# Splitting the 1024 input rows of every weight into two halves of four rows a partition, in a two-layer attention and mixture-of-experts kernel

**Trace summary.** How to read it: one execution, slowest core, us unless ns; L and a number is a source line. 1 busy time by engine, 2 the same in 40 slices (tenths; PEclk the granted TensorE clock), 3 DMA queues, 4 the chain that set the end, 5 groups by cost and what they waited for, 6 DMA issues and landing times.

```text
span 1478.6 us, 21790 instructions
## 1 busy us (share of the span) xinstructions
PE 1419.9 (96%) x9104; PEld 873.1 (59%) x9104; DVE 411.0 (28%) x1175; ACT 229.9 (16%) x478; POOL 43.8 (3%) x86
## 2 busy tenths in 40 slices
PE   6999999999999999999989999999999999999997
PEld 4446779855555555554455477896555555555453
DVE  1485522511111111111137742223111111111112
ACT  1234520200000000000023343011000000000000
POOL 0000000000000000000000000000000000000000
PEclk9999999999999999999999999999999999999999
DMA  9956886169999999999997655731999999999994
GB/s 370 382 218 271 311 345 245 58 260 428 426 427 426 428 429 428 430 428 429 423 350 278 233 218 189 277 114 60 429 427 426 428 428 428 430 427 430 427 429 204
DMA packets 62594, 509.85 MB, mean 345 GB/s; under 512 B 7872, under 2 KB 10688, under 8 KB 31808
## 3 DMA queue, kind: packets, MB, share of 16 engines
q1 hardware_dynamic: 60496, 507.83, 83.3%
q10 hardware_dynamic: 2032, 1.10, 0.2%
HBM read 507.81 MB, written 1.05 MB: 344 GB/s over the span
## 4 chain that ended last, share of the span: by engine, by line
PE 77%; DMA 17%; DVE 4%; ACT 1%; issue 1%; DVEq 0%; SPq 0%; ACTq 0%; POOLq 0%; POOL 0%
PE bank L1501 25%; DMA extra<-in_w_up_dram 16%; PE bank L1522 11%; PE bank L1317 7%; PE bank L1390 7%; PE bank L1534 6%; PE bank L1425 4%; PE bank L1406 4%; PE bank L1494 2%; PE bank L1262 2%; PE bank L1355 1%; PE bank L1270 1%; PE bank L1510 1%; PE bank L1373 1%; PE bank L1294 1%; PE bank L1344 1%
## 5 line engine op out<-in xcount | busy, mean ns | idle before, releaser
L1501 PE MATMUL bank<-ring,hT 128*64 128x256 f32 x3392 | 400.6, 390 | 13.4 <-DMA ring<-in_w_up_dram 10.7
L1501 PEld LDWEIGHTS bank<-ring,hT 128*64 128x64 f32 x3392 | 235.8, 134 | 160.5 <-DMA ring<-in_w_up_dram 16.5
L1151 DVE SCALAR_TENSOR_TENSOR work<-work,bank 128x256 f32<-128x256 f32 x64 | 26.9, 420 | 482.0 <-ACT work L840 482.0
L1522 PE MATMUL bank<-ring,work 128*64 128x512 f32 x672 | 153.4, 598 | 0.0
L1534 PE MATMUL bank<-work,hT 64*128 64x256 f32 x1024 | 127.9, 389 | 2.0 <-DVE hT L1159 2.0
L1317 PE MATMUL bank<-ring,hT 128*128 128x512 f32 (+1 forms) x320 | 128.3, 561 | 1.3 <-ACT hT L730 1.3
L1390 PE MATMUL bank<-hT,ring 128*128 128x256 f32 x512 | 117.7, 384 | 0.0
L1159 DVE COPY hT<-bank 128x512 f32<-128x512 f32 x64 | 44.2, 691 | 258.0 <-PE bank L1522 258.0
L1534 PEld LDWEIGHTS bank<-work,hT 64*128 64x128 f32 x1024 | 93.6, 186 | 37.1 <-issue 24.3
L1390 PEld LDWEIGHTS bank<-hT,ring 128*128 128x128 f32 x512 | 96.0, 192 | 12.7 <-issue 0.7
L1317 PEld LDWEIGHTS bank<-ring,hT 128*128 128x128 f32 x320 | 61.2, 193 | 66.4 <-issue 62.3
(11 more groups left out here) (173 smaller groups left out, 996.1 us busy)
## 6 DMA issues: line engine op xcount, KB each, us to landing
ring<-in_w_gate_dram SPq DMA_DIRECT2D x64, 2048.0 KB, 27.1
ring<-in_w_up_dram SPq DMA_DIRECT2D x42, 2048.0 KB, 27.9
ring<-in_w_down_dram SPq DMA_DIRECT2D x42, 2048.0 KB, 29.6
ring<-in_w_ada_dram SPq DMA_DIRECT2D x24, 2048.0 KB, 12.5
extra<-in_w_up_dram SPq DMA_DIRECT2D x22, 2048.0 KB, 29.1
extra<-in_w_down_dram SPq DMA_DIRECT2D x22, 2048.0 KB, 28.5
ring<-in_w_in_dram SPq DMA_DIRECT2D x16, 2048.0 KB, 12.0
ring<-in_w_out_dram SPq DMA_DIRECT2D x4, 2048.0 KB, 13.5
```

The costliest lines, as they stand in the source:

```text
L1501: ins = pe.matmul(dst[64 * half:64 * half + 64, g * 256:g * 256 + 256], xb[:, cc, :], wv[:, cc, :, half, :], start=(cc == 0 and g == 0), s ...
L1522: ins = pe.matmul(bank[DOWN][64 * out_half:64 * out_half + 64, :], hx[:, j, v * P + 64 * half:v * P + 64 * half + 64], wv[:, m, :, out_hal ...
```

**Starting point.**

| what | value |
|---|---|
| time, median of 3 (lowest to highest) | 1481.18 us (1480.32 to 1484.39) |
| profiled execution: its time, span of its records | 1480.32 us, 1478.6 us |
| TensorE matmul busy, weight loads busy | 1419.9 us (96%), 873.1 us (59%) |
| VectorE, ScalarE, GpSimd busy | 411.0, 229.9, 43.8 us |
| moved by DMA, mean rate | 509.85 MB in 62,594 packets, 345 GB/s |
| packets under 512 B, under 2 KB, under 8 KB | 7,872, 10,688, 31,808 |
| first expert matmul of layer 0, of layer 1 | 304.64 us, 1024.35 us |
| chain of waits in layer 0, expert after expert | one each 13.50 us until 594.88 us; from 602.32 us, DMA pieces of 39.64, 40.12 and 40.12 us with a matmul piece of 3.87 us between, to 735 us |

**Computes.**

```python
cond = jax.nn.silu(c)
for l in range(DEPTH):                                   # DEPTH = 2
    mod = (cond @ w_ada[l] + b_ada[l])[:, None, :]       # w_ada[l]: 1024 x 6144
    sh1, sc1, gt1, sh2, sc2, gt2 = jnp.split(mod, 6, axis=-1)
    h = modulate(rms_norm(x, g_mix[l]), sh1, sc1)
    x = x + gt1 * hybrid_mixer(h, w_in[l], ..., w_pa[l], w_pb[l], w_out[l], pos, row, col)
    h = modulate(rms_norm(x, g_ffn[l]), sh2, sc2)
    x = x + gt2 * grouped_moe(h, w_router, w_gate[l], w_up[l], w_down[l])
...
# hybrid_mixer: z = h @ w_in, two attentions ya and yb on its columns, then
merged = jax.nn.sigmoid(ga) * (ya @ w_pa) + jax.nn.sigmoid(gb) * (yb @ w_pb)
return merged @ w_out
...
# grouped_moe: top 2 of 32 experts for each token; w_gate, w_up: 1024 x 512, w_down: 512 x 1024 each
return (jax.nn.silu(xblk @ w_gate[e]) * (xblk @ w_up[e])) @ w_down[e]
```

**Change tried.** The rows of a weight with 1024 rows are dealt out in two halves: partition p holds rows 4p to 4p+3 and 512+4p to 512+4p+3 (chunk 4h+j is row 512h+4p+j), for w_ada, w_in, the gate and up weights, the router, and all vectors and activations that go with them. Each load of w_in is issued as two DMAs, one for each half, on the same semaphore; a gate or up tile is still one DMA. The down weights go over to four chunks of 128 rows (chunk c is rows 128c to 128c+127), with one row of 4 KB a partition in each chunk, where a partition had four adjacent rows. The moving operands of gate, up and down become contiguous, VectorE writes the gated hidden values in plain order, and stationary operands that took every eighth column (w_out, the transposes of x, the first modulation row) take every fourth. Matmuls of one small group at the start go from 16 to 8. Column transfers of the modulation rows go to 128 partitions with 4 values each, before to 64 with 8. Arithmetic and the order of loads stay.

```diff
@@ -149,6 +149,10 @@
     return items
 
 
+def transfers(it):
+    return 2 if it[0] in ("z", "gate") else 1
+
+
 def plan_slots():
 
 
@@ -161,7 +165,7 @@
 
     def take(it, s):
         before = last.get(s)
-        count[s] += 16
+        count[s] += 16 * transfers(it)
         slot[it], landing[it] = s, count[s]
         last[s] = it
         return before
@@ -350,7 +354,7 @@
         RANK, WEIGHT = 23, 13
 
         xin = work[:, 0:TT * D].rearrange("p (t d) -> p t d", t=TT)
-        fin = work[:, 4096:4096 + TT * D].rearrange("p (t n c) -> p t n c", t=TT, c=DC)
+        fin = work[:, 4096:4096 + TT * D].rearrange("p (t h n j) -> p t h n j", t=TT, h=2, j=4)
 
         ident = con[:, C_ID:C_ID + P]
         ones = con[:, C_ONE:C_ONE + P]
@@ -525,7 +529,7 @@
 
         def rows_8p(w):
 
-            return w.rearrange("(p c) n -> p c n", p=P)
+            return w.rearrange("(h p j) n -> p h j n", h=2, p=P)
 
         def rows_128c(w):
             return w.rearrange("(c p) n -> p c n", p=P)
@@ -533,10 +537,12 @@
         def expert_src(k, l, e):
             w = {"wg": w_gate, "wu": w_up, "wd": w_down}[k][l]
             w = w[e] if isinstance(e, int) else w[bass.ds(e, 1)].rearrange("a r n -> (a r) n")
-            return w.rearrange("(p c) n -> p c n", p=P)
+            return rows_128c(w) if k == "wd" else rows_8p(w)
 
         def expert_dst(k, buf):
-            return buf.rearrange("p (c n) -> p c n", c=4 if k == "wd" else DC)
+            if k == "wd":
+                return buf.rearrange("p (c n) -> p c n", c=4)
+            return buf.rearrange("p (h j n) -> p h j n", h=2, j=4)
 
         def load(eng, it):
             k = it[0]
@@ -544,36 +550,38 @@
             buf = buffer(it)
             if k == "ada":
                 l, jp, cp = ADA[it[1]]
-                src = rows_8p(w_ada[l])[:, 2 * cp:2 * cp + 2, 2 * jp * D:2 * (jp + 1) * D]
-                dst = buf.rearrange("p (c n) -> p c n", c=2)
+                src = rows_8p(w_ada[l])[:, cp // 2, 2 * (cp % 2):2 * (cp % 2) + 2, 2 * jp * D:2 * (jp + 1) * D]
+                eng.dma_start(buf.rearrange("p (c n) -> p c n", c=2), src).then_inc(landed[s], 16)
             elif k in ("z", "gate"):
                 a, n = Z_COLS[it[2]] if k == "z" else (GATE_COL + it[2] * 512, 512)
-                src = rows_8p(w_in[it[1]])[:, :, a:a + n]
-                dst = buf[:, 0:DC * n].rearrange("p (c n) -> p c n", c=DC)
+                src = rows_8p(w_in[it[1]])
+                dst = buf[:, 0:DC * n].rearrange("p (h j n) -> p h j n", h=2, j=4)
+                for half in range(2):
+                    eng.dma_start(dst[:, half], src[:, half, :, a:a + n]).then_inc(landed[s], 16)
             elif k in ("pa", "pb"):
                 src = rows_128c((w_pa if k == "pa" else w_pb)[it[1]])
-                dst = buf.rearrange("p (c n) -> p c n", c=4)
+                eng.dma_start(buf.rearrange("p (c n) -> p c n", c=4), src).then_inc(landed[s], 16)
             elif k == "out":
                 src = rows_128c(w_out[it[1]])[:, 4 * it[2]:4 * it[2] + 4, :]
-                dst = buf.rearrange("p (c n) -> p c n", c=4)
+                eng.dma_start(buf.rearrange("p (c n) -> p c n", c=4), src).then_inc(landed[s], 16)
             else:
-                src = expert_src(*it)
-                dst = expert_dst(k, buf)
-            eng.dma_start(dst, src).then_inc(landed[s], 16)
+                eng.dma_start(expert_dst(k, buf), expert_src(*it)).then_inc(landed[s], 16)
 
         small = [
             (xin[:, :, :], x[0].rearrange("(t p) d -> p t d", p=P)),
             (con[:, 0:C_MASK], const[:, 0:C_MASK]),
-            (c_sb[:, :], c[0].rearrange("(p c) -> p c", p=P)),
-            (b_sb[:, :, :, :], b_ada.rearrange("l (j p c) -> p l j c", j=6, p=P)),
-            (g_sb[:, 0], g_mix.rearrange("l (p c) -> p l c", p=P)),
-            (g_sb[:, 1], g_ffn.rearrange("l (p c) -> p l c", p=P)),
+            (c_sb[:, :].rearrange("p (h j) -> p h j", h=2), c[0].rearrange("(h p j) -> p h j", h=2, p=P)),
+            (b_sb[:, :, :, :].rearrange("p l k (h j) -> p (l k h) j", h=2),
+             b_ada.rearrange("l (k h p j) -> p (l k h) j", k=6, h=2, p=P)),
+            (g_sb[:, 0].rearrange("p l (h j) -> p (l h) j", h=2), g_mix.rearrange("l (h p j) -> p (l h) j", h=2, p=P)),
+            (g_sb[:, 1].rearrange("p l (h j) -> p (l h) j", h=2), g_ffn.rearrange("l (h p j) -> p (l h) j", h=2, p=P)),
             (con[:, C_MASK:NCONST], const[:, C_MASK:NCONST]),
             (qk_gain[:, 0], qn_a.partition_broadcast(P)),
             (qk_gain[:, 1], kn_a.partition_broadcast(P)),
             (qk_gain[:, 2], qn_b.partition_broadcast(P)),
             (qk_gain[:, 3], kn_b.partition_broadcast(P)),
-            (wr_sb[:, 0:DC, :], w_router.rearrange("(p c) e -> p c e", p=P)),
+            (wr_sb[:, 0:DC, :].rearrange("p (h j) e -> p h j e", h=2),
+             w_router.rearrange("(h p j) e -> p h j e", h=2, p=P)),
         ]
         IN_X, IN_CON, IN_C, IN_B, IN_G, IN_TAB, IN_QK, IN_WR = 0, 1, 2, 3, 4, 6, 7, 11
 
@@ -701,8 +709,8 @@
                 l, jp = ADA[4 * b][:2]
                 act.wait_ge(s_arow, b + 1)
                 for q in range(4):
-                    act.dma_start(modraw[64 * (q % 2):64 * (q % 2) + 64, l, 2 * jp + q // 2, :],
-                                  adarow[32 * q:32 * q + 1, :].rearrange("a (p c) -> a p c", c=DC)).then_inc(s_acol, 16)
+                    act.dma_start(modraw[:, l, 2 * jp + q // 2, 4 * (q % 2):4 * (q % 2) + 4],
+                                  adarow[32 * q:32 * q + 1, :].rearrange("a (p j) -> a p j", j=4)).then_inc(s_acol, 16)
 
             def ada_scale(n):
 
@@ -865,8 +873,8 @@
             for q in range(0, 4, 2):
                 g = ("FIN", q)
                 full_wait(act, g)
-                act.activation(fin[:, q // 2, :, 4 * (q % 2):4 * (q % 2) + 4].rearrange("p n c -> p c n"),
-                               ps(g)[:, :].rearrange("p (c n) -> p c n", c=4), ACT.Copy).then_inc(s_fin, 1)
+                act.activation(fin[:, q // 2, q % 2].rearrange("p n j -> p j n"),
+                               ps(g)[:, :].rearrange("p (j n) -> p j n", j=4), ACT.Copy).then_inc(s_fin, 1)
             for t in range(TT):
                 act.wait_ge(s_fin, t + 1)
                 act.wait_ge(s_fin2, t + 1)
@@ -1150,9 +1158,7 @@
                 dve.wait_ge(s_tanh, e + 1)
                 dve.scalar_tensor_tensor(th[:, j], th[:, j], 1.0, bank[GU + j][:, 0:256], ALU.add, ALU.mult).then_inc(s_swish, 1)
                 dve.wait_ge(s_swish, e + 1)
-                dve.scalar_tensor_tensor(hs[:, j].rearrange("p (v n) -> p n v", v=2), th[:, j].rearrange("p (n v) -> p n v", v=2),
-                                         0.5, bank[GU + j][:, 256:512].rearrange("p (n v) -> p n v", v=2),
-                                         ALU.mult, ALU.mult).then_inc(s_hid, 1)
+                dve.scalar_tensor_tensor(hs[:, j], th[:, j], 0.5, bank[GU + j][:, 256:512], ALU.mult, ALU.mult).then_inc(s_hid, 1)
 
             def result(e, j, s_done, s_copied):
                 dve.wait_ge(s_done, e + 1)
@@ -1231,8 +1237,8 @@
             for q in range(1, 4, 2):
                 g = ("FIN", q)
                 full_wait(dve, g)
-                dve.tensor_copy(fin[:, q // 2, :, 4:8].rearrange("p n c -> p c n"),
-                                ps(g)[:, :].rearrange("p (c n) -> p c n", c=4)).then_inc(s_fin2, 1)
+                dve.tensor_copy(fin[:, q // 2, 1].rearrange("p n j -> p j n"),
+                                ps(g)[:, :].rearrange("p (j n) -> p j n", j=4)).then_inc(s_fin2, 1)
 
 
         @block.tensor
@@ -1251,7 +1257,7 @@
                 for n in range(4):
                     cc, t = 2 * q + n // 2, n % 2
                     ins = pe.transpose(ps(g)[:, n * P:(n + 1) * P],
-                                       xin[:, t, cc:D:DC], ident)
+                                       xin[:, t, 512 * (cc // 4) + cc % 4:512 * (cc // 4 + 1):4], ident)
                 full_inc(ins, g)
 
             def keep_clock(l, n):
@@ -1422,7 +1428,7 @@
                             for k in range(4):
                                 if q == 0 and u == 0 and k % 2 == 0:
                                     pe.wait_ge(s_m, 4 * l + (4 * half + k) // 2 + 1)
-                                ins = pe.matmul(ps(g)[:, u * T:(u + 1) * T], wt[:, k, cc:D:DC],
+                                ins = pe.matmul(ps(g)[:, u * T:(u + 1) * T], wt[:, k, 512 * (cc // 4) + cc % 4:512 * (cc // 4 + 1):4],
                                                 gth[:, 0, 4 * half + k, :],
                                                 start=(half == 0 and u == 0 and k == 0), stop=(half == 1 and k == 3),
                                                 skip_group_check=True)
@@ -1495,11 +1501,14 @@
                     full_inc(ins, g)
             def gate_up(g, wt, dst, xb, s):
 
-                wv = wt.rearrange("p (c n u v) -> p c n u v", c=DC, u=2, v=2)
+                if isinstance(wt, list):
```

(14 more changed lines are left out.)

**Effect.** New time over old: 1.0157, so slower.

| | before | changed |
|---|---|---|
| median of 4 (lowest to highest) | 1481.81 us (1480.32 to 1484.39) | 1505.79 us (1504.89 to 1509.77) |
| ratio, 95% interval | | 1.0157 [1.0138, 1.0178] |
| span of the profiled execution | 1478.6 us | 1503.1 us |

A forecast was written before the change was run, and what follows sets the result against it. The prediction took the 16 DMA engines to bind in the two expert stages. From 1481 us it added 18 for smaller pieces and took off 3 for w_out: 1496 us, range 1479 to 1510, slower at 0.79.

The forecast's parts named there:

- the loads set the end of each expert stage: Expert stages: an expert runs every 13.5 us, its 6.29 MB need 14.7 us at 428 GB/s, so the prefetched reserve runs out.
- each contiguous piece costs a DMA engine a fixed time: Expert weight loads: 2,560 added pieces for each of 16 DMA engines, at about 5 to 9 ns each.
- The forecast's way to the other side: Expert loads: 8 KB and 4 KB pieces move as fast as 16 KB ones, leaving only the w_out gain, 1477 us; faster 0.10.
- The size of that term: Cost of added pieces in the expert weight loads: 13 to 23 us, taken as 18 us.
- The 5: Low cost of a piece, in ns: w_out and w_pb loads in 4 KB pieces, mean 414 GB/s, against about 428 at 16 KB.
- The 9: High cost of a piece, up to 9 ns: 385 GB/s with 2 KB pieces of w_in among the loads.
- The w_out matmuls: Before the expert stage of each layer: stride 4 for 8 gives about half back, 1.5 us a layer, -3 us.
- The start: Start of the kernel: doubled tiny loads about even with fewer matmuls there, 0 us.

**Why the prediction was right, and where it missed.**

**Main cause.** The change is 1.6% slower (1505.79 against 1481.81 us) because it cuts the expert weights into smaller contiguous pieces: gate and up loads from 16 KB to 8 KB, down loads from 16 KB to 4 KB a piece. The expert stages are bound by their loads, and the rate at full DMA engines fell from 428 to 417 GB/s, which made each of the two stages 10 us longer. The proof is a run of the kernel before with every row and matmul left in place and only the loads issued in pieces of 8 and 4 KB: 417 GB/s, and expert stages longer by 10.8 and 10.4 us. (Its time of 1504.39 us also holds 3.1 us of a lower granted clock in layer 1, so that it agrees with the changed kernel's to 1.4 us is in part chance.)

**The forecast that the loads set the end of each expert stage: right.** The engines were full in both kernels (share 1.01 and 1.02). With contiguous operands TensorE needs 7.06 us for an expert's gate and up where it took 7.40, and none of it is seen in the pace of the loads. At most about half a microsecond a stage came back: the changed kernel's stages are 10.0 us longer than before, those of the run with cut loads and unchanged matmuls 10.6, one trace each.

**The forecast that each contiguous piece costs a DMA engine a fixed time, so that their number counts: right.** The pieces that a kernel adds for each DMA engine and expert, the rate in 1110 to 1440 us, and how much longer its expert stages got:

| kernel | pieces added | GB/s | per stage | ns a piece |
|---|---|---|---|---|
| before | 0 | 428 | | |
| changed, down tiles put back | 16 | 424 | +4.1 us | 8.8 |
| before, down tiles alone changed | 24 | 422 | +5.8 us | 8.3 |
| changed | 40 | 417 | +10.0 us | 8.6 |
| before, loads cut in pieces | 40 | 417 | +10.6 us | 9.1 |

The last column divides by the pieces of 29 experts: of a stage's 96 loads 9 are issued before the first expert matmul, 87 after it. The two parts add up, 4.1 and 5.8 to 10 us, which a threshold at 4 KB or a cost of the halves' distance would not do. The forecast's way to the other side, that 8 and 4 KB pieces move as fast as 16 KB ones in a steady stream, is out with them. It rested on 414 GB/s "at 8 KB pieces" in 5 to 10 us of the kernel before; that was a misreading, as 266 of that window's 396 packets are under 8 KB. In 15 to 20 us, where 257 of 273 are not, the rate was 421 GB/s, between 417 and 428. The Trainium skill, DMA: Bandwidth & Descriptors, Specifications, gives 512 B as the least transfer for line rate. The trace differs: between 16 KB pieces and 8 and 4 KB ones, all far above that, the rate still fell from 428 to 417 GB/s, so the measurement decides.

**The size of that term: 18 us forecast, 20 measured.** The forecast took the middle of 5 and 9 ns for a piece. The 5 came from a short stretch of 4 KB loads at a mean of 414 GB/s, set against 428, which already contains the cost of 16 KB pieces: the difference belongs to three pieces of every four. Put on the three, 20.8 ns over 16 KB are 7 ns. The 9 came from a window at 385 GB/s as if it held 2 KB pieces alone. It agrees with what was measured, partly by luck: counted by its packets (1,533 in 10 us, where pieces of 16 KB would be 235) the window gives 12 ns for each added piece. Over all 2,560 added pieces an engine, 9 ns would be 23 us; the measured 20 us are those of 29 experts in 32, the rest of the loads being issued before a stage begins.

**The w_out matmuls: 3 us forecast, 1.4 measured.** The forecast took half of the distance to the pace of contiguous operands. With every fourth column for every eighth as stationary operand, 128 records went from 30.7 to 30.0 us in each layer, a quarter to a third of that distance. The direction was right.

**The start: nothing forecast, nothing measured** (+0.1 us to the first expert matmul, with the 0.7 us of layer 0's w_out in it), though by a turn that wasn't foreseen: the group of 8 matmuls with 128 stationary columns took 3.9 us where 16 matmuls with 64, issued in pairs to the two halves of the array, took 2.1, so that the first projection began 1.9 us later. This was made up before the experts: with the 16 matmuls put back the first expert matmul came at 304.72 us, against 304.70.

**Between the layers: not in the forecast at all, 5 us.** TensorE's program got 8 matmuls shorter. In the first norm of layer 1 TensorE then stood still a second time, for 3.19 us after 12 of 32 matmul records, with one 16 KB block of instructions moved in that time, and the granted clock was 0.50 to 0.64 for the matmuls that followed. With those 8 matmuls put back and all else as changed, the second pause was gone, the stretch between the layers took 19.0 us in place of 23.3 (18.3 before), and the time was 1500.79 us. So 4.3 of the 5 us hang on those 8 matmuls, that is, on the length of TensorE's program ahead of this place. That the pause is a wait for the block is inferred from the times. The Trainium skill, Runtime: NRT & Kernel Launch, Instruction fetch mechanics, says that instructions are fetched in 16 KiB blocks and that a taken branch out of the window makes the engine wait for a DMA; the trace agrees, with a block of 0.02 MB moved in each pause behind the branch over the experts' overflow code. The same section of the Trainium skill calls the cost of crossing a 16 KiB boundary mostly hidden; here, right after such a branch and with the DMA engines full, there was a pause of 3.19 us in one kernel and none in its neighbour.

The forecast of 1496 us missed 10 us of the measured 1505.8, inside its range of 1479 to 1510: 5 between the layers, 2 from the cost of a piece, 1.6 from w_out, the rest from small stretches. In one of these, 16 records of layer 1's attention took 1.7 us longer, at a granted clock that fell to 0.58, and the cause of that is open.

**What to carry to other kernels.**

Where loads bind, count the contiguous pieces that each DMA engine has to move, not only the bytes: here each added piece cost some 9 ns, whether a run of 16 KB was cut in two or in four, so a weight tile is best laid out so that each partition reads its rows as one run. Contiguous operands for matmuls are worth next to nothing while TensorE waits for the tiles anyway. When a change alters the length of a program, look at the pauses after branches before blaming the change's content: 8 matmuls more or less moved 4.3 us.

**What the runs showed of the hardware.**

SyncE is held up in issuing DMAs when many small pieces are queued. In the kernel before, an expert load is issued in 0.33 us. In the changed kernel this is 0.37 us at first, while TensorE sets the pace; once the loads do, the issue itself takes about as long as the engines need for one load of 2 MB (5.0 us at 417 GB/s). The queue's own rows (start, length in us), first one of the kernel before, then three of the changed kernel:

```profile
561.82 0.33 SPq L627 DMA_DIRECT2D extra<-in_w_up_dram  x1
...
571.97 4.68 SPq L635 DMA_DIRECT2D ring<-in_w_gate_dram  x1
576.75 4.96 SPq L635 DMA_DIRECT2D extra<-in_w_up_dram  x1
581.81 4.57 SPq L635 DMA_DIRECT2D extra<-in_w_down_dram  x1
```

The engines stayed full, so it cost no rate here, but nothing else could be issued from that queue meanwhile.

A multiplication on VectorE with operands read and written in pairs (128x256) took 611 ns, with plain order 420 ns; in neither kernel is it in the chain of work that ended last.

That the clock can fall after a pause shows in the windows of the changed kernel around the second one. The granted clock is 0.50 (1.2 GHz of 2.4) after the first pause of 5.34 us, 0.64 and then 0.50 after the second, and 1.00 from 774 us on. A pause is not enough for it: after the same wait of 2.39 us in layer 1's attention it was 0.58 in the changed kernel and 1.00 in the kernel before.

```profile
764.00:767.00 3.00, 2.87 (x12) 2.85 (x13) 0.00 (x0) 0.00 (x0) 0.00 (x0) 0.50 1.07 374
...
770.00:772.00 2.00, 1.77 (x10) 1.77 (x10) 0.00 (x0) 0.00 (x0) 0.00 (x0) 0.64 0.99 401
772.00:774.00 2.00, 2.00 (x12) 2.00 (x11) 0.00 (x0) 0.00 (x0) 0.00 (x0) 0.50 1.04 394
774.00:780.00 6.00, 6.00 (x50) 5.52 (x50) 4.43 (x21) 1.41 (x3) 0.00 (x0) 1.00 1.05 405
```
